# Five Strassen pairs' weight sums made by adding DMAs, and a new order around branch C's root and the first output pair

## What was changed

GpSimd, from the start of the feed-forward, builds the summed weight blocks of all five pairs of both layers in a DRAM tensor: 84 DMAs of 256 KB from DRAM to DRAM, 44 that copy and 40 that add to what is there. A pair then takes four loads of the ring (three of 512 KB and one of 256 KB) in place of two. The signs of some sums turn, and the activation sums are written so. VectorE no longer sums weights, and makes the side sums of the pairs 22 to 26 at the start of the layer. On TensorE, branch C's sums of squares move from behind product 4 of pair 26 to ahead of product 5; ScalarE takes the logarithms before the copy of product 4. The gate of pair 26 and branch A's y are made in two halves of the tokens, the second half first and before product 6 is copied. The first output pair runs in the order 0, 3, 4, 5, 2, 1, 6, and all of the second pair follows it.

```diff
-OUT_ORDER = [(0, 0), (0, 3), (1, 0), (0, 1), (0, 2), (0, 4), (0, 5), (0, 6), (1, 3), (1, 1), (1, 2), (1, 4), (1, 5), (1, 6)]
+PAIRS = LATE + (NPROJ, NPROJ + 2)
+PRODUCTS = (0, 1, 2, 3, 5, 4, 6)
+USE = {j: PRODUCTS for j in PAIRS}
+USE[NPROJ] = (0, 3, 4, 5, 2, 1, 6)
+OUT_ORDER = [(g, x) for g in range(2) for x in USE[NPROJ + 2 * g]]
...
+        def load_source(l, j, y):
+            slot_ = a["wst"][LAYER0 + (NPROJ + KD) * l + j]
+            if j not in PAIRS or USE[j][2 * y:2 * y + 2] == (0, 1):
+                return slot_
+            if y == 3:
+                return weight_blocks(l, j)[3]
+            return a["wsum"][l, PAIRS.index(j), y]
...
             for l in range(LAYERS):
-                for j in range(NPROJ + KD):
-                    load(LAYER0 + (NPROJ + KD) * l + j)
+                for k, (j, y) in enumerate(LOADS):
+                    if l == 0 and (j, y) == (PAIRS[0], 1):
+                        sp.wait_ge(SEMS["w_sums"], 16 * NSUMS)
+                    load(LAYER0 + NLOADS * l + k, load_source(l, j, y))
...
                 late(26, 0, 1)
                 d_out()
-                late(26, 2, 3, 5, 4)
+                late(26, 2, 3)
                 c_sums()
-                late(26, 6)
+                late(26, 5, 4, 6)
...
-                    if (g, x) == (0, 0):
+                    if (g, x) in ((0, 0), (0, 4)):
                         pe.wait_ge(*n("y_done", 2))
...
-                late(26, 3, 5, 4)
+                late(26, 3)
                 log_exp()
+                late(26, 5)
                 for g in range(2):
                     full(4 + g)
                     released(af(RC[:, g, :], bank(4 + g), ACT.Ln, bias=epsc[:, 0:1], scale=1.0 / P), 4 + g)
+                late(26, 4)
                 step(act.drain())
                 af(RC[:, :, :], RC[:, :, :], ACT.Exp, scale=-0.5).then_inc(SEMS["c_act"], 1)
                 nc.scalar.preload_act_table_set("exp_and_others")
+                late_gate(26, HF[1])
                 late(26, 6)
-                late_gate(26)
-                log_exp()
...
                 for g, x in OUT_ORDER:
                     out_copied(g, x)
+                    if (g, x) == (0, 0):
+                        late_gate(26, HF[0])
+                    if (g, x) == (0, 3):
+                        log_exp()
...
+            pool.wait_ge(SEMS["ffg"], 1)
+            pairs = [(l, j) for l in range(LAYERS) for j in PAIRS]
+            def sum_step(l, j, x, src, **how):
+                pool.dma_start(sum_block(l, j, x), src, **how).then_inc(SEMS["w_sums"], 16)
+                sums[0] += 1
+            for l, j in pairs:
+                a11, a12, a21, a22 = weight_blocks(l, j)
+                for x, src in ((3, a21), (2, a11), (5, a21), (4, a12)):
+                    sum_step(l, j, x, src)
...
+            pool.wait_ge(SEMS["w_sums"], 16 * sums[0])
+            for l, j in pairs:
+                a11, a12, a21, a22 = weight_blocks(l, j)
+                sum_step(l, j, 3, a22, accum_op=ALU.add)
+                sum_step(l, j, 5, a11, accum_op=ALU.add)
+            pool.wait_ge(SEMS["w_sums"], 16 * sums[0])
+            for l, j in pairs:
+                sum_step(l, j, 2, sum_block(l, j, 3), accum_op=ALU.add)
+            pool.wait_ge(SEMS["w_sums"], 16 * sums[0])
+            for l, j in pairs:
+                sum_step(l, j, 4, sum_block(l, j, 2), accum_op=ALU.add)
...
+                for x in range(4):
+                    side_sum(x)
                 gated(0)
...
                 out_side(0)
-                out_weight(0, 0)
                 late_add(26, 0)
-                out_weight(0, 1)
                 c_end()
+                a_end(HF[1])
                 late_add(26, 1)
-                a_end()
                 join()
+                out_side(2)
                 out_side(1)
-                out_side(2)
+                a_end(HF[0])
+                join()
                 out_side(3)
-                out_weight(1, 0)
-                out_weight(1, 1)
```

More of the change, by code:

```diff
@@ L119, with place_of, layer_loads @@
 LATE_DST = {22: 26, 24: 24, 26: 22}
-LATE_ORDER = (0, 1, 2, 3, 5, 4, 6)
-OUT_ORDER = [(0, 0), (0, 3), (1, 0), (0, 1), (0, 2), (0, 4), (0, 5), (0, 6), (1, 3), (1, 1), (1, 2), (1, 4), (1, 5), (1, 6)]
+PAIRS = LATE + (NPROJ, NPROJ + 2)
[3 more added lines that the diff above has]
+OUT_ORDER = [(g, x) for g in range(2) for x in USE[NPROJ + 2 * g]]
+def place_of(j, x):
+    return divmod(USE[j].index(x), 2)
+def layer_loads():
+    loads = []
+    for j in range(NPROJ + KD):
+        if j in PAIRS:
+            loads += [(j, y) for y in range(4)]
+        elif j - 1 not in PAIRS:
+            loads.append((j, 0))
+    return loads
+LOADS = layer_loads()
+NLOADS = len(LOADS)
+LOAD_AT = {key: k for k, key in enumerate(LOADS)}
+NSUMS = LAYERS * (8 * len(PAIRS) + 2)
 def in_bank(l, j):
@@ L193, in build @@
                      "b_zero", "c_act", "c_dve", "c_in", "c_mul", "c_tok", "d_misc", "d_key", "d_mul", "d_tok", "d_tr", "g_used",
-                     "par2_in", "w2_free", "x1_ready", "x2", "y_done", "dt_ready", "sq_sum", "y_sum", "sa_ready", "tb_ready", "snap", "ff_p", "ff_u", "n_read", "g_snap", "g_read", "g_c", "g_t",
+                     "par2_in", "w2_free", "x1_ready", "x2", "y_done", "dt_ready", "sq_sum", "y_sum", "sa_ready", "tb_ready", "snap", "ff_p", "ff_u", "n_read", "g_snap", "g_read", "g_c", "w_sums",
                      "late_copied", "late_added"):
@@ L387, in build, with ring_at, weight_blocks, sum_block @@
         SIDE = X[:].rearrange("p a b -> p (a b)")[:, 0:4096].rearrange("p (x a b) -> p x a b", x=4, a=4)
-        LATE_W = {22: (PJ2[:, 22, :], PJ2[:, 23, :], PJ2[:, 19, :]), 24: (CA[:, 0, :], CA[:, 1, :], PJ2[:, 16, :]),
-                  26: (PJ2[:, 19, :], R[:, 0:SEQ], POSF[:, :])}
         LATE_GT = {j: GT[0 if j == 24 else 1] for j in LATE}
+        GATE_GT = {22: GT[1], 24: GT[0], 26: GT[0]}
         OSIDE = SC[:, 0:4096].rearrange("p (x a b) -> p x a b", x=4, a=4)
         YLO, YHI = PJ2[:, 24:28, :], PJ2[:, 20:24, :]
-        OUT_W = [(PJ2[:, 12, :], PJ2[:, 13, :], PJ2[:, 16, :]), (PJ2[:, 14, :], PJ2[:, 15, :], PJ2[:, 17, :])]
         OUT_Z = [PJ2[:, 8:10, :], PJ2[:, 10:12, :]]
         LAYER0 = a["wst"].shape[0] - LAYERS * (NPROJ + KD)
+        def ring_at(l, j, y=0):
+            return (LAYER0 + NLOADS * l + LOAD_AT[j, y]) % WSLOTS
+        def weight_blocks(l, j):
+            w0, w1 = (a["wst"][LAYER0 + (NPROJ + KD) * l + j + x] for x in range(2))
+            return w0[:, 0:512], w0[:, 512:1024], w1[:, 0:512], w1[:, 512:1024]
+        def sum_block(l, j, x):
+            y, z = place_of(j, x)
+            return a["wsum"][l, PAIRS.index(j), y, :, 512 * z:512 * z + 512]
+        def load_source(l, j, y):
[5 more added lines that the diff above has]
+            return a["wsum"][l, PAIRS.index(j), y]
+        def pair_block(l, j, x):
+            y, z = place_of(j, x)
+            return ring[:, ring_at(l, j, y), 512 * z:512 * z + 512]
         def bank(b):
@@ L424, in _, with load @@
             w = a["wst"]
-            def load(k):
+            def load(k, src=None):
                 if k >= WSLOTS:
                     sp.wait_ge(*n(f"w_free{k % WSLOTS}"))
-                sp.dma_start(ring[:, k % WSLOTS, :], w[k]).then_inc(SEMS[f"w_ready{k % WSLOTS}"], 16)
+                src = w[k] if src is None else src
+                sp.dma_start(ring[:, k % WSLOTS, 0:src.shape[1]], src).then_inc(SEMS[f"w_ready{k % WSLOTS}"], 16)
             n.base["w_free3"] = 1
@@ L451, in _ @@
             for l in range(LAYERS):
-                for j in range(NPROJ + KD):
-                    load(LAYER0 + (NPROJ + KD) * l + j)
-                    if j == 4:
+                for k, (j, y) in enumerate(LOADS):
+                    if l == 0 and (j, y) == (PAIRS[0], 1):
+                        sp.wait_ge(SEMS["w_sums"], 16 * NSUMS)
+                    load(LAYER0 + NLOADS * l + k, load_source(l, j, y))
+                    if (j, y) == (4, 0):
                         sp.wait_ge(SEMS["x1_ready"], 10)
@@ L458, in _ @@
                             sp.dma_start(out[t], XK[:, t, :]).then_inc(SEMS["x_again"], 16)
-                    if j == NPROJ + WSLOTS - 1:
+                    if (j, y) == (NPROJ, 3):
                         sp.wait_ge(SEMS["x_again"], 16 * KD * (2 * l + 2))
@@ L676, in gate_product @@
                 if i == 0 and x in (2, 3, 5, 6):
-                    pe.wait_ge(SEMS["g_t"], {3: 1, 2: 2, 5: 3, 6: 4}[x])
+                    pe.wait_ge(SEMS["tb_ready"], {3: 1, 2: 2, 5: 3, 6: 4}[x])
                 if at > 1:
@@ L851, in product @@
                 if i in (0, WO) and x in (2, 3, 5, 6):
-                    pe.wait_ge(SEMS["tb_ready"], i + {3: 1, 2: 2, 5: 3, 6: 4}[x])
+                    pe.wait_ge(SEMS["tb_ready"], 4 + i + {3: 1, 2: 2, 5: 3, 6: 4}[x])
                 if i == 0 and x in (0, 1):
@@ L953, in part @@
                 def part(j, lo=0, hi=KD):
-                    r, b = j % WSLOTS, in_bank(l, j)
```

(140 more changed lines are left out.)

## The computation

```python
def second_block(x, positions, pre_norm_g, post_norm_g, w_in, w_out, ...):
    for l in range(DEPTH_2):                      # 2 layers, 512 tokens, width 1024
        h = rms_norm(x, pre_norm_g[l])
        proj = h @ w_in[l]
        (a_val, a_glu, a_gate, b_q, b_f, b_i, b_gate,
         c_xbc, c_dt, c_z, d_cq, d_ckv, d_kr, d_gate) = jnp.split(proj, split_at, axis=-1)
        y_a = conformer_conv_branch(a_val, a_glu, a_gate, ...)   # ends in h * silu(gate)
        y_b = hgrn2_branch(b_q, b_f, b_i, b_gate, ...)
        y_c = ssd_branch(c_xbc, c_dt, c_z, ...)                  # ends in a rms_norm
        y_d = mla_branch(d_cq, d_ckv, d_kr, d_gate, ...)
        y = jnp.concatenate([y_a, y_b, y_c, y_d], axis=-1) @ w_out[l]
        x = x + rms_norm(y, post_norm_g[l])
    return x
```

## The kernel as it stood

| | before |
|---|---|
| time, median of 3 | 1483.83 us (1483.76 to 1484.14) |
| profiled execution | 1483.91 us, span 1481.8 us |
| granted clock of TensorE | 0.999 |
| TensorE (PE) busy | 1459.8 us, 99% |
| VectorE (DVE) busy | 963.4 us, 65% |
| ScalarE (ACT) busy | 456.2 us, 31% |
| GpSimd (POOL) busy | 43.6 us, 3% |
| DMA, SyncE's queue | 116.66 MB |
| DMA, GpSimd's queue | 2.23 MB |

### Its profile

One profiled execution on the slowest core, in us unless ns is written; L12 is line 12 of the kernel. 1 busy time (PEld: TensorE's weight loads), 2 busy tenths in 40 slices (PEclk: granted clock), 3 DMA queues, 4 the chain that ended last, 5 costly groups with the idle time before them and its releaser, 6 DMA issues.

```text
span 1481.8 us, 19050 instructions
## 1 busy us (share of the span) xinstructions
PE 1459.8 (99%) x7324; PEld 1106.2 (75%) x7324; DVE 963.4 (65%) x1709; ACT 456.2 (31%) x950; POOL 43.6 (3%) x40
## 2 busy tenths in 40 slices
PE   9999999999999999999999999999999999999997
PEld 6886777888888888888888854555878845556875
DVE  6849477623778666777634257778784476877864
ACT  3674544430121111111100142233543342243442
POOL 0252000000000000000000000000000000000000
PEclk9999999999999999999999999999999999999999
DMA  5211111142113222222222232112132312111132
GB/s 218 86 43 58 57 58 58 58 162 86 71 58 115 85 86 86 85 86 86 85 86 95 73 118 71 43 58 72 44 127 87 115 57 71 43 58 43 58 123 77
DMA packets 38297, 120.10 MB, mean 81 GB/s; under 512 B 4000, under 2 KB 8352, under 8 KB 37696
## 3 DMA queue, kind: packets, MB, share of 16 engines
q1 hardware_dynamic: 37872, 116.66, 22.5%
q0 software_dynamic: 336, 2.23, 0.4%
HBM read 112.58 MB, written 6.29 MB: 80 GB/s over the span
## 4 chain that ended last, share of the span: by engine, by line
PE 91%; DVE 6%; DVEq 1%; issue 1%; ACT 1%; DMA 0%; SPq 0%; ACTq 0%
PE PS L865 21%; PE PS L962 16%; PE PS L932 9%; PE PS L685 5%; PE PS L536 5%; PE PS L1234 4%; PE PS L809 4%; PE PS L1411 3%; PE PS L990 3%; PE PS L1387 3%; PE PS L525 2%; PE PS L641 2%; PE PS L1033 1%; PE PS L1081 1%; PE PS L1049 1%; PE PS L779 1%
## 5 line engine op out<-in xcount | busy, mean ns | idle before, releaser
L962 PE MATMUL PS<-HN,ring 128*128 128x512 f32 x576 | 258.0, 595 | 0.0
L962 PEld LDWEIGHTS PS<-HN,ring 128*128 128x128 f32 x576 | 107.1, 190 | 120.9 <-issue 118.6
L865 PE MATMUL PS<-SC 128*128 128x257 f32 x624 | 144.0, 380 | 1.7 <-DVEq L2221 1.6
L1746 ACT ACTIVATE SC<-PS 128x257 f32<-128x257 f32 x60 | 23.1, 384 | 371.4 <-PE PS L865 292.3
L865 PEld LDWEIGHTS PS<-SC 128*128 128x128 f32 x624 | 118.2, 190 | 19.5 <-DVEq L2221 2.5
L2857 DVE SCALAR_TENSOR_TENSOR SC<-SC 128x512 f32<-128x512 f32 x120 | 90.1, 751 | 6.0 <-DVE SC L2840 1.0
L865 PE MATMUL PS<-HN,ring 128*128 128x257 f32 x352 | 79.8, 380 | 0.0
L865 PEld LDWEIGHTS PS<-HN,ring 128*128 128x128 f32 x352 | 66.8, 190 | 9.5
L536 PE MATMUL PS<-HN,ring 128*128 128x257 f32 (+1 forms) x320 | 71.6, 383 | 0.0
L536 PEld LDWEIGHTS PS<-HN,ring 128*128 128x128 f32 x320 | 60.4, 190 | 10.1 <-issue 1.0
L1234 PE MATMUL PS<-HN,ring 128*128 128x256 f32 x256 | 56.4, 380 | 0.0
(11 more groups left out here) (582 smaller groups left out, 2657.0 us busy)
## 6 DMA issues: line engine op xcount, KB each, us to landing
ring<-wst SPq DMA_DIRECT2D x188, 512.0 KB, 3.3
outT<-X SPq DMA_DIRECT2D x18, 256.0 KB, 4.4
X<-xT SPq DMA_DIRECT2D x16, 264.0 KB, 5.7
X<-outT SPq DMA_DIRECT2D x16, 256.0 KB, 5.0
V<-small POOLq DMA_DIRECT2D x2, 1024.0 KB, 7.1
outT<-X SPq DMA_DIRECT2D x4, 384.0 KB, 2.6
V<-s5w SPq DMA_DIRECT2D x1, 1280.0 KB, 10.5
consts<-cst SPq DMA_DIRECT2D x1, 1236.0 KB, 13.1
```

The lines of the kernel that those rows point to most:

```text
L865: ins = mm(PS[at % 8 // 2][:, at % 2, 0:257], left[:, b * P:b * P + P], right[:, b, :], start=(b == 0), stop=(b == 3))
L962: ins = mm(bank(b), ring[:, r, i * P:i * P + P], HN[:, i, 0:SEQ], start=(i == 0), stop=(i == KD - 1))
```

## A guess before measuring

TensorE, busy 99% of the span, was taken as the bound, with its 4.9 us of waits at the output pairs as ceiling; 1.25 x 2 = 2.5 us saved, other terms nothing; forecast 1481.2 us, range 1478.8 to 1486.

## Measured

About level: a run takes 0.18% more time than it did.

| | before | after |
|---|---|---|
| time, median of 20 | 1484.51 us (1483.72 to 1485.58) | 1487.41 us (1485.08 to 1489.78) |
| ratio | 1 | 1.0018, 95% interval 1.0012 to 1.0024 |
| span of the profiled execution | 1481.8 us | 1486.5 us |
| TensorE busy in the span | 1459.8 us | 1461.2 us |

The changed kernel is slower by 2.9 us. Its times differ from run to run more than those of before: 4.7 us between the fastest and the slowest run in place of 1.9. The mean granted clock goes with them, from 0.999 in the fastest of the twenty runs to 0.996 in the slowest; the profiled one, at 1488.34 us, is 0.9 us above the median. All times in this text are of undisturbed runs: one execution of the last experiment's ten, which took 2560.7 us at a granted clock of 0.556, is left out.

What follows compares the result with a forecast made beforehand.

Steps and rivals of the forecast that it cites:

- The step that failed: Feed-forward: the 84 adding DMAs carry some 22 MB, at 1,024 KB in 7.1 us about 150 us, far less than the feed-forward.
- The strongest way to the other side: DRAM-to-DRAM adding DMAs run several times slower, delaying feed-forward loads or first layer's pair 22 some 10 us: 1491 us; chance 0.18.
- The output pairs: First output pair of each layer: TensorE's two waits, 2.45 us per layer, fall to 1.2, saving 2.5 us over both layers.
- The first wait: First output pair: (0, 3) waits for product 6's bank of pair 26, 1.8 us over both layers; about 1.0 us still waits.
- The second: First output pair: (0, 1) waits for branch A's y, 3.1 us over both layers; later products still wait 0.2 us.
- The side sums at the start of the layer: Layer's start: the side sums moved there fit into an idle stretch of 8.1 us.
- the three and a half loads a pair: Weight loads of the pairs: 3.3 us each, two products to a load, they keep up with products of 1.7 us.

Runs made afterwards that it cites:

- the last experiment: Changed kernel with its DMAs issued four per feed-forward step, and branch A's last gate and y made whole again: 1487.68 us, ratio 1.0018 to the kernel before.

## Afterwards

### Why the prediction was wrong, and where it was right

**Main cause of the outcome.** The kernel became slower because GpSimd issues all 44 copies at once at the start of the feed-forward. From 450 to some 495 us the DMA engines are full, and the weight loads that the feed-forward itself needs, 1 MB for each step, land 11.0 to 13.6 us after their issue in place of 3.1 to 4.9. The step leaves them 11.2 us (issued at 453.0, needed at 464.3), so TensorE stood still for 2.17 and 2.81 us, and behind the longer gap its granted clock fell to 0.50 (1.2 GHz) for about 3.5 us, 1.7 us more. With the same 84 DMAs added to the unchanged kernel, unread, the time rose by 5.9 us; with the changed kernel's DMAs issued four to a step it fell from 1487.4 to 1480.3 us, and without any of them to 1480.4.

**The step that failed** is the one that priced the DMAs by their sum: 22 MB at the rate of one earlier transfer, about 150 us, "far less than the feed-forward", and so at nothing in the sum that gave 1481.2 us. The estimate itself held: they ran from 448 to some 583 us, 135 us. But the feed-forward does not ask when the sums are done; the first load that reads one is issued at 1022.6 us. It asks how long each of its own loads takes meanwhile, and that cost, 2.17 + 2.81 us of waits and 1.7 us by the clock in the changed kernel's trace, 5.9 us for the DMAs alone, is what the forecast had at nothing. An average rate hides a burst: over 40 us the two queues together moved 267 GB/s, and the ring, with a fifth of the engines' time, got 2.10 MB in 28 us, 75 GB/s, where before the change all DMA together moved 87 GB/s on average from 440 to 600 us.

The Trainium skill says of this, in "DMA: Bandwidth & Descriptors", section "Issuing engines are not separate DMA queues", that DMAs started by scalar, sync or gpsimd run on the same 16 DMA engines and interleave. The traces agree: a queue that belongs to another engine held 79.9% of their time and stretched the ring's loads from 3.3 to 12.2 us. The section gives no shares; here it was 80 to 20 over the 28 us in which both had work.

**The strongest way to the other side** (delayed loads of the feed-forward, some 10 us, at a chance of 0.18) had the place right and the reason wrong. It asked for DMAs several times slower than the estimate. They were as fast as estimated; it took only that 44 of them were queued at once.

**The output pairs.** The forecast saw two waits of TensorE in each layer, 0.9 us for the bank that product 6 of pair 26 leaves and 1.55 us for branch A's y, and said that 1.25 us of them would go. Measured: 1.6 us went in each layer. The first wait was read rightly. It was forecast at about 1.0 us and stayed at 0.88, because the copy of product 6 stands behind the first half gate; with the gate whole and behind that copy, TensorE went on within 0.06 us. The second was misread, and that its size came out near is luck. What ended it in the kernel before was ScalarE's copy of the first output product, which frees a bank: it stood behind the whole gate and a table load, and TensorE went on at 1099.44, 0.6 us before branch A's y was ready (1100.07). The change puts that copy ahead of the second half gate and of the table load, and the wait is gone. The halves serve something else: the new order's third product reads branch A's y. With gate and y whole it waited 2.95 us a layer for it, and the kernel took 1487.7 us, 7.4 us more than with halves, part of it by the clock.

**The other terms.** The side sums at the start of the layer and the three and a half loads a pair in place of two cost nothing that shows: without the DMAs from DRAM to DRAM, no wait on a load is left in the two layers and the kernel is 4.0 us faster than before.

**What stays open.** The traces explain 3.2 of these 4.0 us. The spans of the recorded instructions differ by 3.4 us (medians of all runs, 1481.9 before and 1478.5 with the DMAs paced); the rest lies outside them, where the kernel before spends 2.0 to 3.2 us and the paced one 1.7 to 1.9, and no run shows why. Nor was it tried what the weight sums' removal from VectorE gives without the new order, or whether the old order with ScalarE's copy of the first output product moved ahead of the gate would have won as much.

### What to carry to other kernels

Background DMAs are priced by what they do to the foreground load that has the least time to spare, not by their total time: compare the time that a foreground load has between its slot's release and its first use (here 11.2 us) with its landing time while the other queue is full (11.0 to 13.6 us). Where the background work has hundreds of microseconds, issue it in small groups tied to the progress of the foreground; here one wait for every four DMAs turned a loss of 2.9 us into a gain of 4.0 us. And a wait is named by what ends it in the trace: here the row said a copy on ScalarE, and the plan was built for data from VectorE.

### What the runs showed of the hardware that was not expected

- TensorE's clock fell behind short gaps: after an idle time of 2.81 us (feed-forward) and of 2.95 us (the whole gate) the granted clock was 0.50 for the next 3.5 to 6 us; after 2.17 us in the same kernel, and after three of 1.6 to 1.8 us, it stayed at 1.00. Matmuls that took 1.89 us for eight took 3.75 at the lower level, so such a gap cost 1.7 to 3.1 us beyond itself in these traces.
- The copies (256 KB each, DRAM to DRAM) did not need the engines to themselves to be quick: issued in groups of four beside the ring's loads they landed in 4.3 us (median from 440 to 520 us), issued 44 at once in 17.7 us (median from 453 to 481 us).
